# Delta rule, triangular inverse: the transpose of X by transposing the updated X at four of five levels

## The edit

At levels 1 to 4 TensorE transposes the updated X into PSUM, where it multiplied W and the transpose of X; ScalarE copies the outcome over the old transpose, where VectorE subtracted the product from it. Level 5, which has no part 1, stays.

```diff
                         if lv < LEVELS - 1:
                             pe.wait_ge(x_up, lv + 1)
-                        units(WL, XT).then_inc(xt_done, 1)
+                            for u in range(U16):
+                                last = pe.transpose(ps[:, 4 + u // 4, (u % 4) * P:(u % 4 + 1) * P], XI[:, u, :], IDENT)
+                            last.then_inc(xt_done, 1)
+                        else:
+                            units(WL, XT).then_inc(xt_done, 1)
@@ ScalarE, the last pass of the input projection
                 if k == 0:
                     left(S_IN2 + 5 * PS, P_IN2 + 4, 0, GA[:, 0, :], norm=N_IN2)
+                    continue
+                for j in range(STEP):
+                    lv, part = level_part(k, j)
+                    if part == 2 and lv < LEVELS - 1:
+
+                        act.wait_ge(xt_done, lv)
+                        act.activation(XT[:].rearrange("p u c -> p (u c)"), flat_high, ACT.Copy).then_inc(xt_up, 1)
@@ VectorE
                         dve.tensor_tensor(flat_x, flat_x, high, ALU.subtract).then_inc(x_up, 1)
-                    else:
+                    elif lv == LEVELS - 1:
                         dve.wait_ge(xt_done, lv)
                         dve.wait_ge(xt_up, lv)
                         dve.tensor_tensor(flat_xt, flat_xt, high, ALU.subtract).then_inc(xt_up, 1)
```

## The program it belongs to

```python
a = jnp.einsum("bhncd,bhnsd->bhncs", k_beta, k) * decay
t_mat = jnp.eye(C, dtype=jnp.float32) + jnp.where(strict, a, 0.0)
rhs = jnp.concatenate([v_beta, k_beta * jnp.exp(g)[..., None]], axis=-1)
sol = lax.linalg.triangular_solve(t_mat, rhs, left_side=True, lower=True, unit_diagonal=True)
u, w = sol[..., :Dv], sol[..., Dv:]
```

## The kernel as it stood

| | |
|---|---|
| median of 3 runs | 2658.7 us (2655.74 to 2659.17) |
| profiled execution, its own time | 2658.73 us |
| its span in the profile | 2656.9 us |
| TensorE matmul busy | 2623.4 us (99%) |
| VectorE busy | 1446.3 us (54%) |
| ScalarE busy | 1103.3 us (42%) |
| low part of a weight step, VectorE | 2291 ns each |
| granted TensorE clock, mean | 0.997 |

### One profiled run, no edit

The page is one execution under the profiler, slowest core; times in us unless marked ns, Lnnn a source line. Parts: engine busy times, 40 slices in busy tenths (PEclk is TensorE's granted clock), DMA queues, the critical chain, the costliest instruction groups (busy, mean ns, idle before and its releaser), DMA issues.

```text
span 2656.9 us, 28683 instructions
## 1 busy us (share of the span) xinstructions
PE 2623.4 (99%) x12404; PEld 2188.8 (82%) x12404; DVE 1446.3 (54%) x1241; ACT 1103.3 (42%) x954; POOL 38.5 (1%) x54
## 2 busy tenths in 40 slices
PE   7999999999999999999999999999999999999998
PEld 6888888888888888888888888887888888888886
DVE  4465555544455445667658796544554544455443
ACT  4444444433344334455225344443444433344432
POOL 0000000000000000001000000000000000000000
PEclk9999999999999999999999999999999999999999
DMA  7544555566555556655324365554555556555563
GB/s 271 186 160 141 191 192 189 186 195 190 192 188 188 186 187 187 235 175 174 111 80 143 113 190 175 180 166 127 174 200 180 190 190 190 193 188 187 186 195 127
DMA packets 121132, 471.56 MB, mean 177 GB/s; under 512 B 7248, under 2 KB 7888, under 8 KB 119600
## 3 DMA queue, kind: packets, MB, share of 16 engines
q1 hardware_dynamic: 119152, 458.19, 53.0%
q0 software_dynamic: 1856, 11.54, 1.2%
HBM read 465.51 MB, written 4.19 MB: 177 GB/s over the span
## 4 chain that ended last, share of the span: by engine, by line
PE 96%; DVE 3%; ACT 1%; DMA 0%; issue 0%; SPq 0%; POOL 0%; POOLq 0%; ACTq 0%
PE ps L637 29%; PE ps L638 29%; PE ps L641 29%; PE ps L848 2%; DVE conv_out L1791 1%; PE ps L676 1%; PE ps L611 1%; PE ps L734 1%; DVE weights_lo L1593 1%; PE ps L1100 1%; PE ps L1116 1%; DMA residual<-in_x 0%; PE ps L1020 0%; PE ps L1022 0%; ACT weights_hi L1184 0%; PE ps L945 0%
## 5 line engine op out<-in xcount | busy, mean ns | idle before, releaser
L1593 DVE TENSOR_TENSOR weights_lo<-weights_raw,weights_hi 128x2048 fp32r<-128x2048 f32 x432 | 989.5, 2291 | 965.9 <-ACT weights_hi L1184 965.9
L1184 ACT ACTIVATE weights_hi<-weights_raw 128x2048 fp32r<-128x2048 f32 x432 | 828.2, 1918 | 1173.9 <-PE ps L641 1168.0
L637 PE MATMUL ps<-weights_hi,stationary_hi 128*128 128x512 f32 x2432 | 960.5, 395 | 12.0 <-DVE weights_lo L1593 7.3
L638 PE MATMUL ps<-weights_lo,stationary_hi 128*128 128x512 f32 x2432 | 949.6, 390 | 0.0
L641 PE MATMUL ps<-weights_hi,stationary_lo 128*128 128x512 f32 x2432 | 751.2, 390 | 0.0
L637 PEld LDWEIGHTS ps<-weights_hi,stationary_hi 128*128 128x128 f32 x2432 | 458.2, 188 | 109.3 <-issue 10.7
L641 PEld LDWEIGHTS ps<-weights_hi,stationary_lo 128*128 128x128 f32 x2432 | 458.2, 188 | 96.7
L638 PEld LDWEIGHTS ps<-weights_lo,stationary_hi 128*128 128x128 f32 x2432 | 458.3, 188 | 93.1 <-issue 0.7
L637 PE MATMUL ps<-weights_hi,hidden_hi 128*128 128x512 f32 x1024 | 398.8, 389 | 0.0
L638 PE MATMUL ps<-weights_lo,hidden_hi 128*128 128x512 f32 x1024 | 398.4, 389 | 0.0
L641 PE MATMUL ps<-weights_hi,hidden_lo 128*128 128x512 f32 x1024 | 315.3, 389 | 0.0
(11 more groups left out here) (290 smaller groups left out, 975.0 us busy)
## 6 DMA issues: line engine op xcount, KB each, us to landing
weights_raw<-in_w SPq DMA_DIRECT2D x128, 1024.0 KB, 5.2
weights_raw<-in_w_in SPq DMA_DIRECT2D x80, 1024.0 KB, 5.2
weights_raw<-in_w_up SPq DMA_DIRECT2D x64, 1024.0 KB, 4.8
weights_raw<-in_w_down SPq DMA_DIRECT2D x64, 1024.0 KB, 5.4
weights_raw<-in_w_out SPq DMA_DIRECT2D x32, 1024.0 KB, 5.4
weights_raw<-in_wk SPq DMA_DIRECT2D x16, 1024.0 KB, 5.3
weights_raw<-in_wv SPq DMA_DIRECT2D x16, 1024.0 KB, 5.3
weights_raw<-in_wq SPq DMA_DIRECT2D x16, 1024.0 KB, 5.3
```

The source lines that it names most:

```text
L637: pe.matmul(o, xh, WHI[:, slot, j, c * BANK:(c + 1) * BANK], start=first and j == 0, stop=False)
L638: pe.matmul(o, xh, WLO[:, low, j, c * BANK:(c + 1) * BANK], start=False, stop=False)
L1184: act.activation(WHI[:, s % NSPLIT], RAW[:, s % NRAW], ACT.Copy).then_inc(hi_ready, 1)
L1593: dve.tensor_tensor(WLO[:, s % NRAW], RAW[:, s % NRAW], WHI[:, s % NSPLIT].bitcast(F32), ALU.subtract).then_inc(lo_ready, 1)
```

## On the chip

The kernel needs nearly the same time, 0.27% less.

The changed kernel takes 2650.5 us (median of 7 runs, 2649.14 to 2651.35); before it took 2658.7 us in the 7 runs beside it (2654.15 to 2659.17). The ratio is 0.9973, with a 95% interval of 0.9964 to 0.9982: 7.2 us less by the ratio, 8.2 us by the medians. The predicted time was 2651.5 us, with a range of 2648.8 to 2654.8.

A forecast was written before the change was run, and what follows sets the result against it. The prediction took TensorE to bound the kernel at the inverse; 1.80 us less a level, 7.2 us over four, gave 2651.5 us, range 2648.8 to 2654.8. Up to 0.2 us at each of two levels was allowed inside the range.

The forecast's parts named there:

- TensorE bounds this stretch: In the pass holding the inverse, TensorE, busy 99% of the span, goes from work to work; shortening its work shortens the kernel.
- A product takes 3.49 us and sixteen transposes 1.69 us: Updating the transposed inverse at four levels: transposes replace the product, 1.80 us less a level, 7.2 us over four.
- ScalarE's copy hides behind half a step of weight matmuls: After the transposes: ScalarE's 1.88 us copy out of PSUM fits into about 2.6 us of TensorE work, some 0.5 us spare.
- ScalarE's next weight split comes late: Where the copy falls mid-step, the 1.92 us split follows it, delaying VectorE's low part and masking: up to 0.2 us at each of two levels.
- VectorE's relief: At the four changed levels VectorE loses 9.2 us of work, which pays nothing, since TensorE does not wait for it.
- The strongest way to no gain: Late split delays the masked product about 2 us a level, TensorE idles, clock sags: 2659 us; chance of within 0.2%: 0.27.

## Afterwards

### Why the prediction was right

The kernel got faster by 7.2 us (ratio 0.9973, interval 0.9964 to 0.9982), and the cause is TensorE's own time: sixteen transposes hold it 1.66 us where the product held it 3.49 us, at four levels, 7.3 us in all. The stretch of the trace that holds the inverse shrank by 7.36 us, from 152.26 to 144.90 us. This is shown from both sides: with the product put back and ScalarE's copy kept, that stretch took 152.22 us and the kernel 2658.6 us, ratio to before 1.0004; with the transposes made twice (3.41 us a level) the stretch took 151.91 us and the kernel 2656.0 us, ratio to before 0.9998. (Both ratios are to 25 further runs of the kernel before, with a median of 2656.4 us.)

Point by point:

- *TensorE bounds this stretch, so its saved time counts in full.* Right. From level 1 on it waited for nothing at the parts of the inverse before, and waits for nothing after.
- *A product takes 3.49 us and sixteen transposes 1.69 us, by the transposes at level 0: 1.80 us a level, 7.2 us.* Right; the new transposes took 1.66 us, so the term is 1.83 us a level and 7.3 us.
- *ScalarE's copy hides behind half a step of weight matmuls with some 0.5 us to spare.* Right, though 0.5 us does not follow from the figures given for it: 2.6 less 1.88 us is 0.7. Measured, the product starts 2.54 us after the copy does and 0.66 us after it ends, and 0.15 us of that is the handover from ScalarE to TensorE, for which the prediction names nothing. With the copy made twice, 1.91 us more of it delayed the product by 1.40 us, which gives 0.51 us to spare.
- *ScalarE's next weight split comes late, behind the copy, and may cost up to 0.2 us at each of two levels.* It cost nothing. At level 2 VectorE, which waits for that split, is done with the low part 0.32 us before it is wanted for the masking. The term was an allowance and should have been 0; the predicted time holds no part of it.
- *VectorE's relief pays nothing.* Right: with VectorE making the copies in 2.29 us each, the kernel took 2650.6 us, against 2650.5 us with ScalarE making them, and the stretch of the inverse 144.90 us with either.
- *The strongest way to no gain, a masked product late by about 2 us at each level with the clock sagging, 2659 us.* It did not come about; TensorE waited for no masking, and the granted clock was 1.00 from 1290 to 1380 us before and after.

The medians differ by 8.2 us and the two profiled spans by 8.5 us, 1 us more than the cause gives. In the two profiles the surplus sits where the change does nothing, in a stretch whose granted clock differs from one execution to another; the last section shows it. It is no gain of the change. For the executions without a trace this is inferred, not shown; against those 25 further runs the medians differ by 5.9 us. So it is partly luck that the predicted 2651.5 us and the measured 2650.5 us lie so close: the time of a whole execution moves by more than that (the traced stretch alone by 3.2 us) with a clock outside the inverse, which the prediction does not treat. The predicted gain of 7.2 us against the 7.36 us of the stretch is no luck.

### What to carry to other kernels

When TensorE is full and a matrix is kept together with its transpose, ask whether the second update can be a transpose of the first: here it cost half the instructions of an fp32 product (16 against 32 for the same sixteen blocks) at the same pace of 0.10 to 0.11 us each. Check what is read out of PSUM, the memory that TensorE writes to, by the gap until TensorE next needs it: 2.5 us here from the copy's start to the product's start, of which 0.15 us goes for the handover from ScalarE, against 1.9 us for the copy on ScalarE or 2.3 us on VectorE. Here the copy fitted on either engine, and the choice was free. Read such a gain from the stretch where it acts: 7.36 us there was plain in two single traces, while whole executions of one kernel lay 5 us apart.

### What the runs showed of the hardware

One stretch some 206 us behind the inverse, untouched by the change, takes from 6.4 to 9.5 us for the same instructions. It begins with 32 matmuls of two columns each (the sums of squares for the layer norm) and ends at a small product half a step later. The timeline of it in the kernel before, in the changed kernel, and in the one with the transposes made twice:

```profile
1630.29 4.54 PE L1045 MATMUL ps<-squares,conv_squares 128*128 128x2 f32 x32
...
1639.81 0.59 PE L1050 MATMUL ps<-conv_rstd_diag,squares 128*128 128x256 f32 x2
```

```profile
1623.39 3.63 PE L1049 MATMUL ps<-squares,conv_squares 128*128 128x2 f32 x32
...
1631.30 0.59 PE L1054 MATMUL ps<-conv_rstd_diag,squares 128*128 128x256 f32 x2
```

```profile
1628.27 3.63 PE L1049 MATMUL ps<-squares,conv_squares 128*128 128x2 f32 x32
...
1634.63 0.59 PE L1054 MATMUL ps<-conv_rstd_diag,squares 128*128 128x256 f32 x2
```

The same stretch by windows in the same three kernels (window, us, busy time and instructions of TensorE, its weight loads, VectorE, ScalarE and GpSimd, then the granted clock, the DMA share and GB/s):

```profile
1630.30:1639.80 9.50, 9.50 (x45) 8.40 (x44) 0.64 (x3) 3.19 (x2) 0.72 (x1) 0.64 0.37 112
```

```profile
1623.40:1631.30 7.90, 7.90 (x45) 6.96 (x44) 0.64 (x3) 3.19 (x2) 0.72 (x1) 0.78 0.41 133
```

```profile
1628.30:1634.60 6.30, 6.30 (x45) 5.80 (x44) 0.64 (x3) 3.19 (x2) 0.72 (x1) 1.00 0.53 169
```

The granted clock averages 0.64, 0.78 and 1.00 of 2.4 GHz, and the stretch takes 9.52, 7.91 and 6.36 us. The averages below 1.00 mix spells at 1.2 GHz with spells at 2.4 GHz: in the kernel before the granted clock was 1.00 from 1631.5 to 1632.5 us and 0.50 from 1633.5 to 1639.0 us. The stretch's length follows neither the change nor the moment at which the stretch is reached: the kernel with the copy on VectorE, which has the change's transposes, showed 9.52 us; the one with the product put back, which starts the stretch at 1628.67 us, showed 6.35 us, and the one with the copy made twice, which starts it at 1628.77 us, 9.27 us. Where the clock fell, in four of the six traces, what TensorE did before was the run of two-column matmuls; in the other two traces the same run left it at 1.00. The 1.61 us between before and after are the surplus of the profiled spans, less 0.48 us by which the changed kernel reached the inverse later: 7.36 + 1.61 - 0.48 is 8.5 us. Why an execution meets the low clock here for a short spell, a long one or none stays open.

On the transposes themselves: sixteen are issued 0.104 us apart (1.66 us / 16), while each is recorded with 0.273 us: the records overlap, and their sum, 4.4 us, would misprice them. The Trainium skill, page "TensorE: Matmul & The Clock Gate", section "Part 4: PE-mode transpose", puts one 128x128 bf16 transpose at about 275 ns in one kernel's context, and says that the output lands in PSUM and so needs a copy by VectorE behind it. The trace agrees on the record's length (273 ns, here in fp32 and with a modelled end) and on PSUM, from which the transposes are copied here; but the copy need not be VectorE's: ScalarE makes it in 1.88 us for sixteen, and VectorE in 2.29 us.
